# Feed-forward product of the two halves taken by GpSimd in place of VectorE

### What does this kernel compute?

```python
def conv_ffn(h, w_up, conv_w, w_down):          # D_FF = 2816
    u = dwconv3(h @ w_up, conv_w)               # depthwise, width 3 along the tokens
    a, bval = u[..., :D_FF], u[..., D_FF:]
    return (jax.nn.silu(a) * bval) @ w_down
```

### What does the change do?

The product and its waits leave VectorE's `conv` and become a `conv` of GpSimd's program. Its place in `order()`, its operands (bf16, in SBUF) and the events that it waits for and raises are as before; the event is now raised by GpSimd.

```diff
--- before.py
+++ after.py
@@ -1471,7 +1471,6 @@
                                        mod_column(l, 2, d, int(t == 0)), r, ALU.mult,
                                        ALU.add).then_inc(*tick(dve_wrote, "out_add", l, h, t, d))
 
-            act_left = []
 
             def conv(l, j, t):
                 if j is not None:
@@ -1493,19 +1492,6 @@
                         e.scalar_tensor_tensor(c[:, 0:W - 1 + right], u[:, c0 + 1:c0 + W + right],
                                                column("wcf", o + 2), c[:, 0:W - 1 + right], ALU.mult,
                                                ALU.add).then_inc(*tick(dve_wrote, what, l, j, t))
-                if act_left:
-                    key = act_left.pop()
-                    kl, kj, kt = key
-                    w.wait_ge(*at("conv_done", *key))
-                    w.wait_ge(*at("silu", *key))
-                    if kj >= GROUPS[-1][GSZ]:
-                        w.wait_ge(*at("down_mm", kl, NGRP - 2, 4, 7))
-                    elif GROUP_OF[kj] > 1:
-                        w.wait_ge(*at("down_mm", kl, GROUP_OF[kj] - 2, 4, 7))
-                    e.tensor_tensor(act_chunk(kj)[:, cols(kt)], conv_tile(key, 0), conv_tile(key, 1),
-                                    ALU.mult).then_inc(*tick(dve_wrote, "act_out", *key))
-                if j is not None:
-                    act_left.append((l, j, t))
 
             def down(l, g, t, d):
                 W = TILE_W[t]
@@ -1654,12 +1640,30 @@
                 if j == NFF - 1 and l + 1 < DEPTH:
                     win(l + 1, 0)
 
+            act_left = []
+
+            def conv(l, j, t):
+
+                if act_left:
+                    key = act_left.pop()
+                    kl, kj, kt = key
+                    w.wait_ge(*at("conv_done", *key))
+                    w.wait_ge(*at("silu", *key))
+                    if kj >= GROUPS[-1][GSZ]:
+                        w.wait_ge(*at("down_mm", kl, NGRP - 2, 4, 7))
+                    elif GROUP_OF[kj] > 1:
+                        w.wait_ge(*at("down_mm", kl, GROUP_OF[kj] - 2, 4, 7))
+                    e.tensor_tensor(act_chunk(kj)[:, cols(kt)], conv_tile(key, 0), conv_tile(key, 1),
+                                    ALU.mult).then_inc(*tick(pool_wrote, "act_out", *key))
+                if j is not None:
+                    act_left.append((l, j, t))
+
             def down(l, g, t, d):
                 if g == NGRP - 1 and t == tiles_of(l)[0] and d == 0 and l + 1 < DEPTH:
                     win(l + 1, 1)
 
             do = dict(mod=mod, head=head, turn=turn, backward=backward, fetch_in=fetch_in, fetch=fetch, fetch_out=fetch_out,
-                      gate=gate, down=down,
+                      gate=gate, conv=conv, down=down,
                       fetch_up=fetch_up, up=up)
             for kind, *args in order():
                 if kind in do:
```

### Where does the old version spend its time?

The page is one execution under the profiler, slowest core; times in us unless marked ns, Lnnn a source line. Parts: engine busy times, 40 slices in busy tenths (PEclk is TensorE's granted clock), DMA queues, the critical chain, the costliest instruction groups (busy, mean ns, idle before and its releaser), DMA issues.

```text
span 3109.7 us, 44807 instructions; the slowest of 8 cores (3100.7 to 3109.7 us)
## 1 busy us (share of the span) xinstructions
PE 2745.0 (88%) x14275; PEld 1248.4 (40%) x14275; DVE 1735.1 (56%) x2717; ACT 1624.3 (52%) x2546; POOL 420.3 (14%) x469
## 2 busy tenths in 40 slices
PE   3678799999998589999995888999999858999996
PEld 2445233245453244444442452223444323444443
DVE  1424543435353579988874243333344357998863
ACT  3525799932213365555643258998222226555654
POOL 0001201033432100000000111000433310000000
PEclk8889899999999899999998899999999988999997
DMA  9021566310211121221100412000212212221102
GB/s 218 28 65 39 89 95 94 51 29 19 47 21 29 34 48 22 36 40 21 38 15 4 88 47 51 1 1 1 46 29 36 32 34 52 38 42 28 28 8 109
DMA packets 43170, 136.34 MB, mean 44 GB/s; under 512 B 4416, under 2 KB 5184, under 8 KB 41920
## 3 DMA queue, kind: packets, MB, share of 16 engines
q0 software_dynamic: 27360, 95.56, 18.5%
q1 hardware_dynamic: 15584, 37.91, 3.9%
HBM read 220.62 MB, written 8.39 MB: 74 GB/s over the span
## 4 chain that ended last, share of the span: by engine, by line
PE 77%; DVE 9%; ACT 5%; issue 4%; DMA 3%; POOL 1%; DVEq 0%; ACTq 0%; SPq 0%; POOLq 0%
PE ps L807 37%; PE ps L982 10%; PE ps L1046 9%; PE ps L966 7%; PE ps L1010 4%; PE ps L1023 3%; DMA big<-x 2%; DVE tmp L1323 2%; ACT area L1095 2%; PE ps L802 1%; DVE hT L1326 1%; DVE tmp L1486 1%; POOL tmp L1582 1%; PE ps L923 1%; PE ps L902 1%
## 5 line engine op out<-in xcount | busy, mean ns | idle before, releaser
L807 PE MATMUL ps<-hT,ring 128*128 128x512 bf16 (+1 forms) x6272 | 1378.2, 371 | 2.9 <-DVE latT L1515 2.5
L807 PEld LDWEIGHTS ps<-hT,ring 128*128 128x128 bf16 x6272 | 616.9, 99 | 669.5 <-issue 33.4
L1224 ACT ACTIVATE area<-ps 128x1024 bf16<-128x1024 f32 (+1 forms) x584 | 538.4, 1105 | 26.2 <-PE ps L966 17.9
L1234 ACT ACTIVATE tb<-ps 128x512 bf16<-128x512 f32 (+1 forms) x288 | 165.0, 574 | 611.3 <-PE ps L807 585.0
L1461 DVE TENSOR_TENSOR tmp<-ps,tb 128x512 f32<-128x512 f32 (+1 forms) x288 | 190.3, 661 | 454.0 <-ACT tb L1234 236.0
L1243 ACT ACTIVATE pbuf<-ps 128x512 bf16<-128x512 f32 (+1 forms) x396 | 224.3, 570 | 355.6 <-PE ps L807 355.2
L982 PE MATMUL ps<-area 128*128 128x512 bf16 (+1 forms) x1168 | 356.5, 387 | 6.5 <-DVE big L1443 5.2
L1493 DVE SCALAR_TENSOR_TENSOR tmp<-pbuf,smalls_sb,tmp 128x512 bf16<-128x512 bf16 (+2 forms) x378 | 272.9, 722 | 41.1 <-DVE tmp L1486 2.3
L1486 DVE SCALAR_TENSOR_TENSOR tmp<-pbuf,smalls_sb,tmp 128x512 bf16<-128x512 bf16 (+2 forms) x378 | 270.9, 717 | 37.3 <-ACT tmp L1259 36.2
L1627 POOL TENSOR_TENSOR tmp<-tmp 128x512 f32<-128x512 f32 (+1 forms) x144 | 173.8, 1207 | 754.6 <-DVE tmp L1461 754.2
L1515 DVE SCALAR_TENSOR_TENSOR latT<-ps,modT,latT 128x512 f32<-128x512 f32 x320 | 223.5, 743 | 55.3 <-PE ps L1046 51.0
(11 more groups left out here) (118 smaller groups left out, 2303.3 us busy)
## 6 DMA issues: line engine op xcount, KB each, us to landing
ring<-wmod POOLq DMA_DIRECT2D x48, 512.0 KB, 6.3
ring<-win POOLq DMA_DIRECT2D x48, 512.0 KB, 8.2
ring<-wup POOLq DMA_DIRECT2D x42, 512.0 KB, 5.4
area<-rope SPq DMA_DIRECT2D x40, 256.0 KB, 2.7
big<-x SPq DMA_DIRECT2D x4, 2048.0 KB, 31.0
area<-dftl SPq DMA_DIRECT2D x32, 256.0 KB, 2.6
area<-wdn POOLq DMA_DIRECT2D x8, 1024.0 KB, 9.6
out<-hT SPq DMA_DIRECT2D x4, 2048.0 KB, 6.8
```

Of the source, the lines that this page charges most:

```text
L807: ins = e.matmul(banks[b][:, 0:TILE_W[t]], weight_cols(key, half)[:, k, :], hT[:, k, cols(t)], start=k == 0, stop=k == 7)
L1224: e.activation(out=prob((l, pi))[:, :, 0:W], in_=ps[:, b:b + 2, 0:W], func=AF.Exp, scale=0.125).then_inc(*tick(act_wrote, "exp", l, pi))
```

### What were the times without the change?

| | before |
|---|---|
| median of the runs | 3113.72 us |
| profiled execution, its time / span of its slowest core | 3111.22 / 3109.7 us |
| TensorE busy | 2745.0 us (88%) |
| VectorE busy | 1735.1 us (56%) |
| ScalarE busy | 1624.3 us (52%) |
| GpSimd busy | 420.3 us (14%) |
| chain that ended last | PE 77%, DVE 9%, ACT 5%, POOL 1% |
| the products (L1505), 198 in all | 417 ns each, median |

### Faster or slower?

The edit cost 1.2% of the run time.

The kernel with the product on GpSimd takes 3152.6 us (median of 4 runs, 3150.71 to 3187.54) against 3115.0 us: a ratio of 1.0121, 95% interval 1.0098 to 1.0144. It is slower by about 38 us, inside the range and on the side that was forecast, some 12 us short of the predicted 3165 us.
Lines of the page after: busy time of the engines, the chain that ended last, and the groups of GpSimd's product (L1656), the two convolution steps (L1492 and L1485, L1493 and L1486 before) and the adds of the down pieces (L1501, L1515 before).

A forecast was written before the change was run, and what follows sets the result against it. The prediction took TensorE as never resting in the second feed-forward part, with VectorE almost level. It summed 3114 + 63 (tiles without down pieces) - 10 (given back) to about 3165 us, range 3095 to 3220.

The forecast's parts named there:

- the work taken off VectorE is worth little: Second feed-forward part: about 80 us less VectorE work, hidden by TensorE's time in layer 1; some could show in layer 0.
- a blocked tile costs 0.75 us: Tiles without down pieces: steps and GpSimd's product take turns, so VectorE needs 4.29 us, 0.75 over TensorE.
- the 87 such tiles of the forecast: Tiles without down pieces, 40 in layer 1 and 47 in layer 0, a fifth short: 30 + 33 us lost.
- down pieces hide the product: Where down pieces follow a tile, GpSimd's product hides behind their adds, and the lighter VectorE gives back some 10 us.
- the 10 us given back: Where down pieces follow: the gain from a VectorE lighter by its products, some 10 us, subtracted in the sum.
- steps and products taking turns: Convolution steps read two SBUF tensors, so they and GpSimd's 1.26 us products were expected to alternate.

### Why was the prediction right, and which terms were off?

**The main cause.** GpSimd's product reads two tensors in SBUF, and so do VectorE's convolution steps, four for each tile; the two don't run side by side. Nearly every one of the 198 products held one step back, by 0.69 us on average (186 steps, 127.6 us in all), more than the 0.42 us of product that VectorE gave away. With GpSimd only writing in the product's place, all waits as in the change, the steps were back at 0.72 us and the kernel at 0.9993 of before (95% interval 0.9973 to 1.0013). With the product left on VectorE and GpSimd multiplying two constant tiles beside it, for nobody, the kernel took 3226.91 us against 3112.86. So the cost is the reading at that time, and not who makes the product. The Trainium skill, in "SBUF — State Buffer", section "Who interferes with whom", has the same: a VectorE instruction with two SBUF inputs contends with a GpSimd instruction that reads SBUF and not with one that only writes. The write-only kernel's 0.72 us and the changed kernel's 1.46 us agree with both halves of it.

**That the work taken off VectorE is worth little: right.** The prediction held that TensorE's time hides it in layer 1, that some of it could show in layer 0, and that it gives back some 10 us. With VectorE lighter by its products and nothing held back the ratio was 0.9993, with 1 inside its interval; on core 2 the two feed-forward parts were 9.8 us shorter, some 8.6 of them in layer 0.

**That a blocked tile costs 0.75 us: too dear.** Down pieces are the down projection's matmuls that run between the tiles of the next group, each with a VectorE add behind it. For a tile without them the prediction added GpSimd's whole 1.26 us to VectorE's steps, got 4.29 us, and set that against 3.55 us of TensorE. Both were too long. The trace after shows 3.74 us a tile on VectorE: the product starts while the step before is still running, and the step behind it starts before the product ends, so that the turns overlap at both ends, and 0.71 us is added where the whole 1.26 was put in. And TensorE needs 3.46 us (228 matmuls in 49.37 us without a pause); the 3.55 came from a mean over the whole part. A blocked tile then costs 0.29 us. Of the 87 such tiles of the forecast 63 lie together, in the first group of chunks and the second half of the last. For these it had some 46 us; at 0.29 us each they make 18, and they lost 19.2 us. The other 24 open a group and lie in the stretches of the next point.

**That down pieces hide the product: wrong as the kernel orders it.** The prediction let the product lie beside VectorE's adds, which have one SBUF input. But there the product mostly starts when ScalarE's SiLU is done, and that falls among the steps of the next tile, so nearly every product met a step. With the 24 opening tiles (some 17 us) and the 10 us given back, the forecast for these stretches was a loss of some 7 us; they lost 22.0. The mechanism itself holds: with one more wait, for the steps of the tile behind, the product did lie beside the adds, those stretches came back to 664.7 us from 687.2 (665.2 before), and the kernel took 3129.47 us in place of the change's 3152.6.

**Why the sum came out near.** The tiles that lie together were forecast at 46 us and lost 19.2, the stretches with down pieces at 7 and lost 22.0; 53 us was forecast in all (51 as rounded to 3165) and 38 measured. That the sum came so near is luck in part: the two errors went opposite ways. The mechanism, steps and products taking turns, was the one that the runs showed.

**What the prediction left out.** Where VectorE lags, TensorE doesn't only wait. Behind a wait of 3.7 us in layer 1 it ran 12 matmuls in 5.28 us in place of 2.75, with a granted clock of 0.83 in those 20 us, so that this wait cost more than its own length.

### What carries over to other kernels?

Before moving work from VectorE to GpSimd, look at what VectorE runs beside it: if those operations read two tensors in SBUF, a GpSimd operation that reads SBUF stops them while it runs, and the move can cost VectorE more (0.69 us a tile here) than it takes away (0.42). Look for the place beside operations that take one of their two tensors from PSUM (the adds here stayed at 0.74 us), and tie the moved work there by a wait; left to start when its inputs are ready, it falls where it falls. And ask first whether the engine that is relieved sets the time at all: here TensorE did, and 82 us less on VectorE gave back some 10. The held steps cost most where VectorE had next to no slack: where it had been 95 to 96% busy, as against 87 to 88%.

### What did the runs show of the hardware that was not expected?

The hold goes both ways and looks whole, not like a sharing. A step of 0.75 us that meets GpSimd's product ends 0.54 to 0.55 us after the product does, whether the product began 0.34 us before the step (2751.69 and 2752.03 in the changed kernel) or together with it (2782.70 and 2782.68 in the kernel where GpSimd multiplies constants): its data seem to move only once GpSimd is done. In the changed kernel all 186 held steps fit: on its slowest core 165 ended 0.53 to 0.57 us after the product, and 21 of half the length 0.27 to 0.29 us. Three steps that started in the last 0.2 us of a product weren't held. In the other direction, in the changed kernel, the product takes 1.15 to 1.16 us when it meets no running step, 1.25 us when it starts 0.23 us before a running step ends (2751.69), and 1.47 us when it starts 0.45 us before (at 2659.03, beside the step of 2658.74).

A product of two bfloat16 tensors of 128 x 512 took GpSimd 1.15 to 1.16 us undisturbed, hardly less than the 1.26 us of a float32 sum of that size in the mixer part, where VectorE took 0.42 us for the product. Memsets of the same size took 0.52 to 0.53 us, and steps that started inside one took their 0.75 us.
